# One layer of a hybrid S5 and sparse-attention encoder: the S5 scan moved to VectorE in runs, its output mixed before the key scores

### What is the reference?

```python
z = x @ w_in                                # u, q, k, v, iq, ik, iw, gates
# S5: complex diagonal recurrence over the frames, 32 groups of 64 states
h[t] = abar * h[t-1] + bbar @ u[t];  y = gelu(Re(c @ h) + d * u)
val, gate = split(y @ w_glu);  ssm_out = val * sigmoid(gate)      # the GLU
# DSA: the indexer chooses 256 keys for every query
score = sum_h(relu(iq_h @ ik / 8) * iw_h / 8 ** 0.5)     # visible keys only
sel = top_k(score, 256);  attn = softmax(q @ k[sel] / 8) @ v[sel]
mixed = (g_ssm * ssm_out + g_attn * (attn @ w_attn_proj)) @ w_out
# then LayerNorm, a mixture of 64 experts (6 per token), LayerNorm
```

### Which lines change?

The prompt's 128 blocks are scanned by VectorE: eight runs of 16 blocks advance together, then the ends of the runs are carried on, then each run is corrected by the powers of the step's factor. GpSimd keeps the eight sample blocks. Two index projections go before and between the products of B, four more behind them; the mixing of the S5 output follows, in four parts, with three projections and 48 scores between them. The other 72 scores stand between the matmuls of the first five GLU steps. The selection starts after those. Buffers are placed anew, and several loads and stores move to other places in their queues.

```diff
-SELECT = 49064
+RUN = 16
+NRUN = NJ // RUN
+SELECT = 46272
...
+        SCORES_Y = (4, 4, 8, 8)
+        SCORES_GLU = {0: (6, 5, 5), 1: (6, 5, 5), 2: (6, 4, 4), 3: (5, 4, 4), 4: (5, 4, 4)}
+        CACHED_KEYS_AT = 2
+        RELS, REST = (0, 1, 2), (3, 4, 5, 6, 7)
...
 (tensor)
+            z_index(0, EIGHT)
...
             for gp in range(GP):
-                b = claim(("b", gp), "b_ready")
+                b = claim(("b", gp), "b_by_vector" if gp % 2 else "b_by_scalar")
...
+                if gp == GP // 2 - 1:
+                    z_index(1, EIGHT)
...
+            turn_index(0)
+            for i in range(2, 6):
+                z_index(i, REST)
+                turn_index(i - 1)
...
+            for q4 in range(4):
+                mix(q4)
...
+                score(SCORES_Y[q4])
+                if q4 < 3:
+                    z_index(6 + q4, REST)
+                turn_index(5 + q4)
+                score(SCORES_Y[q4])
+                turn_y(q4)
...
                         filled(last, (key, d, c))
+                        score(count)
...
 (gpsimd)
-                scan((6, 6, 6, 6, 11, 13, 15, 18, HC)[i])
+                if i == 1:
+                    scan_sample()
...
 (vector)
+            def advance_runs(k):
+                prod = scr[:, 0:NRUN * 4 * GP].rearrange("p (s o i g) -> p s o i g", s=NRUN, o=2, i=2)
+                prev = runs[:, :, k - 1, :, :].rearrange("p s a g -> p s (a g)")
+                step(tt(prod.rearrange("p s o i g -> p s o (i g)"),
+                        a8[:].rearrange("p o i g -> p o (i g)").unsqueeze(1).broadcast_to([P, NRUN, 2, 2 * GP]),
+                        prev.unsqueeze(2).broadcast_to([P, NRUN, 2, 2 * GP]), ALU.mult))
+                hn = runs[:, :, k, :, :]
+                step(tt(hn, hn, prod[:, :, :, 0, :], ALU.add))
+                step(tt(hn, hn, prod[:, :, :, 1, :], ALU.add))
...
+            for k in range(1, RUN):
+                advance_runs(k)
...
+            for n in range(1, NRUN):
+                carry_end(n)
+            for n in range(1, NRUN):
+                correct_run(n)
+            dve.memset(slot[:], 0.0).then_inc(s("prompt_states"), 1)
...
-            CHOOSE_AFTER_SCORES, CHOOSE_GLU = 42, 8.2
-            for i in CHOOSING:
-                if i == NT - 1:
-                    await_bank(dve, ("cik", 3))
-                add_scores(i)
-            dve.memset(zeros, 0.0).then_inc(s("zeros_ready"), 1)
-            choose(CHOOSE_AFTER_SCORES)
+            CHOOSE_GLU = 8.6
+            for count in SCORES_Y:
+                add_scores(2 * count)
...
             for d in range(DK):
                 for c, (t0, n) in enumerate(TOK_CHUNKS):
+                    counts = SCORES_GLU.get(m, (0, 0, 0))
+                    add_scores(counts[0] + counts[1])
...
-                    choose(CHOOSE_GLU if m < 3 * DK - 2 else 0)
+                    add_scores(counts[2])
+                    if m >= max(SCORES_GLU):
+                        choose(CHOOSE_GLU)
                     m += 1
             choose(1e9)
```

More of the change, by code:

```diff
@@ L163, in layer_program @@
[L163 to L169, removed]
+        u2s = at(R + 4384, NG, BL, GC)
+        ba = at(41952, 2, GP, BL, GC)
+        bopT = at(32928, 2, GP, P)
+        xin = [at(32928 + i * DM, DM) for i in range(NT - 1)] + [at(46560, DM)]
+        zlag = at(47584, 16, 7 * GC)[0:GC]
+        kpad = at(8704, NG, BL, GC)[0:GC]
+        skip = at(13312, NG, GC)[0:GC]
@@ new lines, in layer_program @@
+        cst = at(14848, 2, 2, P)
+        u64 = at(46048, DS)
+        scr = at(12800, 1024)
+        a8k = at(14336, RUN, 2, 2, GP)
+        w_i = at(37280, DK, 584)
+        iqT = at(41952, 4, 4, P)
+        ikT = at(44000, KEYS)
+        zi = at(47136, 2, 640)
+        rel_a, rel_b = at(11392, 4, 512), at(29760, 4, 512)
+        cikd = at(13312, 16, P)
+        rtmp_i, rtmp_q = at(49440, 4, 10, 8), at(36800, 4, 10, 8)
+        y2 = at(13440, BL, P)
+        y2s = at(48416, BL, P)
+        yT = at(32928, 4, T)
@@ L171, in layer_program @@
         wgs = at(R, 2, 16, P)
         sg = at(R + 4096, 4, 384)
-        w_q = at(34816, DK, 768)
-        qT = at(41088, 4, T)
-        zq = at(45440, 2, 768)
+        w_q = at(37280, DK, 768)
+        qT = at(30400, 4, T)
+        zq = at(34752, 2, 768)
         kT = at(R, NKV, KEYS)
[L178 to L189, removed]
+        v_tm = at(46592, 25, P)
+        kdup = at(36288, 2, 256)
+        ckd = at(43424, 4, 256)
+        pr = [at(34752 + 2 * SEQ * j, 2, SEQ) for j in range(3)]
+        pr_s = [at(8704, 2, PAST + DEC), at(34752, 2, PAST + DEC)]
+        pT = at(40896, 2, 512)
@@ L344, in layer_program, with in_turn, take @@
                     score_no[i, c0, h] = len(score_no)
+        SCORES_Y = (4, 4, 8, 8)
+        SCORES_GLU = {0: (6, 5, 5), 1: (6, 5, 5), 2: (6, 4, 4), 3: (5, 4, 4), 4: (5, 4, 4)}
+        CACHED_KEYS_AT = 2
+        RELS, REST = (0, 1, 2), (3, 4, 5, 6, 7)
+        rel_at = lambda i, m: (rel_a if i < 6 else rel_b)[:, m % 4, :]
+        def in_turn():
+            left = list(score_no)
+            def take(n):
+                out_ = left[:n]
+                del left[:n]
+                return out_
+            return take
+        score_width = lambda i, c0: min(512, keys(i)[1] - c0)
+        last_score = lambda i: (i, score_keys(i)[-1][1], NH - 1)
         @block.tensor
@@ L418, in _, with z_index, turn_index @@
                 filled(last, ("bt", q4))
+            def z_index(i, pool):
+                r = rows(i)
+                if i == 0:
+                    pe.wait_ge(s("w_i_loaded"), 16)
+                for key, c0, n in (("iq", 0, 512), ("ik", 512, 72)):
+                    b = claim((key, i), "zi_ready", i + 1, pool=pool)
+                    for k in range(DK):
+                        last = mm(psum[0:r, b, 0:n], xT[:, k, tok(i)], w_i[:, k, c0:c0 + n],
+                                  start=k == 0, stop=k == DK - 1)
+                    filled(last, (key, i))
+            def turn_index(i):
+                r = rows(i)
+                pe.wait_ge(s("zi_roped"), i + 1)
+                b = claim(("ikT", i), "ikT_ready", pool=REST)
+                filled(tr(psum[:, b, 0:r], zi[0:r, i % 2, 512:640], ident[0:r, 0:r]), ("ikT", i))
+                if i in CHOOSING:
+                    b = claim(("iqT", i), "iqT_ready", pool=REST)
+                    for q in range(4):
+                        last = tr(psum[:, b, q * P:q * P + r], zi[0:r, i % 2, q * P:(q + 1) * P], ident[0:r, 0:r])
+                    filled(last, ("iqT", i))
+            EIGHT = tuple(range(8))
+            z_index(0, EIGHT)
+            pe.wait_ge(s("u2s_ready"), 16 * NJS)
+            b = claim("uts", "uT_ready")
+            for g in range(NG):
+                last = tr(psum[:, b, g * NJS:(g + 1) * NJS],
+                          u2s[0:NJS, g, :, :].rearrange("p t c -> p (t c)"), ident[0:NJS, 0:NJS])
+            filled(last, "uts")
             pe.wait_ge(s("uT_ready"), 9)
@@ L444, in _ @@
                             filled(last, ("k", q4, e))
[L447 to L456, removed]
@@ L469, in scores @@
-            def scores(i):
-                r = rows(i)
-                pe.wait_ge(s("ikT_ready"), i + 1)
-                if i == NT - 1:
[L473 to L497, removed]
@@ L498, in _ @@
-            turn_index(NT - 1)
-            scores(NT - 2)
-            scores(NT - 1)
-            pe.wait_ge(s("m_loaded"), 16 * BL)
[L504 to L537, removed]
+            next_scores = in_turn()
+            def score(count):
+                for i, c0, h in next_scores(count):
+                    r, n, e = rows(i), score_width(i, c0), h % 2
+                    if (c0, h) == (0, 0):
+                        pe.wait_ge(s("ikT_ready"), i + 1)
+                        if i == NT - 1:
+                            pe.wait_ge(s("cik_ready"), 4)
+                        pe.wait_ge(s("iqT_ready"), i - 1)
+                    b = claim(("s", i, c0, h), "rel_ready", pool=RELS)
+                    filled(mm(psum[0:r, b, 0:n], iqT[e * 64:(e + 1) * 64, i % 4, h // 2, 0:r],
+                              ikT[e * 64:(e + 1) * 64, keys(i)[0] + c0:keys(i)[0] + c0 + n],
+                              start=True, stop=True), ("s", i, c0, h))
@@ new lines, in _, with mix @@
+            turn_index(0)
+            for i in range(2, 6):
+                z_index(i, REST)
+                turn_index(i - 1)
+            def mix(q4):
+                for sample in (1, 0):
+                    r, j0 = (NJS, NJ + 1) if sample else (NJ, 0)
+                    for e in range(2):
+                        claim(("y", sample, q4, e), "y2s_ready" if sample else "y_ready", pool=REST)
+                    o = lambda g, e: psum[0:r, banks.at["y", sample, q4, e][0], g * P:(g + 1) * P]
+                    for g in range(4):
+                        for e in range(2):
+                            n = 2 * (4 * q4 + g) + e
```

(253 more changed lines are left out.)

145 lines of the change are left out of this document (30 added, 115 removed).

### What does the profiler show before the change?

The page is one execution under the profiler, slowest core; times in us unless marked ns, Lnnn a source line. Parts: engine busy times, 40 slices in busy tenths (PEclk is TensorE's granted clock), DMA queues, the critical chain, the costliest instruction groups (busy, mean ns, idle before and its releaser), DMA issues.

```text
span 2214.0 us, 24191 instructions
## 1 busy us (share of the span) xinstructions
PE 2064.6 (93%) x8178; PEld 1164.4 (53%) x8178; DVE 892.8 (40%) x2174; ACT 507.9 (23%) x1011; POOL 572.0 (26%) x964
## 2 busy tenths in 40 slices
PE   8999599999999999998999897999999999999990
PEld 6655256666665656555555454444444444444440
DVE  4204497989896540042155653111111111111115
ACT  2324443101024661031033100111111111111122
POOL 0078870010134000100122252222222222222224
PEclk9999799999999999999999998999999999999995
DMA  4160004111010002205311231899999999999995
GB/s 130 46 69 3 1 4 133 40 38 48 3 29 19 1 6 53 57 1 167 134 58 57 62 138 62 321 367 365 362 367 372 369 368 368 363 367 367 372 335 177
DMA packets 126738, 365.20 MB, mean 165 GB/s; under 512 B 30849, under 2 KB 78722, under 8 KB 108866
## 3 DMA queue, kind: packets, MB, share of 16 engines
q1 hardware_dynamic: 106066, 290.21, 35.3%
q0 software_dynamic: 20016, 72.88, 13.0%
q10 hardware_dynamic: 576, 1.05, 0.1%
HBM read 310.82 MB, written 53.04 MB: 164 GB/s over the span
## 4 chain that ended last, share of the span: by engine, by line
PE 82%; POOL 5%; DVE 3%; DMA 3%; ACT 3%; issue 2%; SPq 2%; POOLq 0%; DVEq 0%; ACTq 0%
PE psum L820 21%; PE psum L548 11%; PE psum L834 10%; PE psum L686 8%; PE psum L704 6%; PE psum L560 4%; ACT arena L1246 3%; PE psum L812 3%; PE psum L390 3%; PE psum L757 3%; PE psum L621 2%; PE psum L640 2%; PE psum L607 2%; PE psum L748 2%; SPq L859 2%
## 5 line engine op out<-in xcount | busy, mean ns | idle before, releaser
L1246 ACT ACTIVATE arena<-psum 128x256 f32<-128x256 f32 (+8 forms) x714 | 337.0, 500 | 1500.1 <-PE psum L820 445.0
L820 PE MATMUL psum<-arena 128*128 128x512 f32 x1088 | 480.2, 594 | 1.1 <-DVE arena L2007 1.1
L820 PEld LDWEIGHTS psum<-arena 128*128 128x128 f32 x1088 | 202.6, 191 | 230.5 <-issue 229.3
L1678 DVE TENSOR_SCALAR_CACHE_REDUCE arena<-arena 128x384 uint8<-128x384 f32 (+6 forms) x238 | 259.9, 1151 | 1.2
L834 PE MATMUL psum<-arena 128*128 128x512 f32 x544 | 244.8, 593 | 0.5 <-ACT arena L1246 0.5
L548 PE MATMUL psum<-arena 128*128 128x384 f32 (+1 forms) x768 | 235.8, 470 | 4.3 <-DMA arena<-in_w_glu 4.3
L2012 DVE TENSOR_TENSOR arena<-arena,psum 128x256 f32<-128x256 f32 x68 | 28.6, 421 | 454.4 <-ACT arena L1246 454.4
L1205 POOL TENSOR_TENSOR carry<-ones 1x1 f32<-1x1 f32 x135 | 52.1, 386 | 568.5 <-DVE arena L2021 521.1
L548 PEld LDWEIGHTS psum<-arena 128*128 128x128 f32 x768 | 146.6, 191 | 93.1 <-DMA arena<-in_w_glu 4.4
L686 PE MATMUL psum<-arena 128*128 128x384 f32 (+1 forms) x576 | 178.6, 473 | 5.9 <-DMA arena<-in_w_attn_proj 5.9
L834 PEld LDWEIGHTS psum<-arena 128*128 128x128 f32 x544 | 98.3, 191 | 98.7 <-issue 98.0
(11 more groups left out here) (269 smaller groups left out, 2422.3 us busy)
## 6 DMA issues: line engine op xcount, KB each, us to landing
arena<-in_w_exp_gu SPq DMA_DIRECT2D x69, 2048.0 KB, 8.9
arena<-in_w_exp_down SPq DMA_DIRECT2D x68, 1024.0 KB, 7.6
arena<-in_w_in SPq DMA_DIRECT2D x24, 512.0 KB, 4.5
arena<-in_x_prompt SPq DMA_DIRECT2D x10, 512.0 KB, 4.1
arena<-in_w_glu SPq DMA_DIRECT2D x16, 256.0 KB, 4.9
arena<-in_w_attn_proj SPq DMA_DIRECT2D x16, 256.0 KB, 4.5
arena<-in_w_out SPq DMA_DIRECT2D x1, 4096.0 KB, 13.0
x_d<-arena SPq DMA_DIRECT2D x8, 512.0 KB, 2.9
```

The lines of the kernel that those rows point to most:

```text
L820: last = mm(psum[:, 2, :], xgT[u][:, k, :], ewg[u][:, k, :], start=k == 0, stop=k == DK - 1)
L1246: return act.activation(dst, src, fn, **kw)
L1678: ins = ts(hits[g % 2][0:r, 0:n], score(i), thr[0:r, g:g + 1], None, op, ALU.add, accum_out=cnt[0:r, g:g + 1])
```

### How long did it take before?

| | |
|---|---|
| median of 3 runs | 2215.47 us (2215.3 to 2216.44) |
| profiled execution | 2216.15 us, span 2214.0 us |
| busy: TensorE, VectorE, ScalarE, GpSimd | 93%, 40%, 23%, 26% of the span |
| mean granted TensorE clock | 0.962 |
| first product of B to the GLU's start | 104.2 to 355.0 us |
| GLU on TensorE | 355.0 to 590.8 us |
| first mask of attention | 697.6 us |

### What happened to the run time?

Slower: a run takes 0.6% more time than it did.

The changed kernel takes 2229.71 us (median of 10 runs, 2226.59 to 2232.65) against 2215.39 us of the kernel before (10 runs). The ratio is 1.006, 95% interval 1.0049 to 1.0072: slower by 14 us. The profiled execution has a span of 2228.7 us, against 2214.0.

The account below looks back on a forecast made before the run. VectorE's selection was taken to bound the start of attention: starting near 358 us and lasting about 344, it ends at 702, 5 us after the old first mask, plus 1 us for a lower clock: 2221 us, range 2206 to 2236.

Parts of the forecast that it names:

- the end of the selection: On VectorE, before attention's first mask: it decides when attention may begin; forecast at 702 us, 5 us after the old first mask.
- The slack: Between the selection's end on VectorE (686.4 us) and the first mask (697.6) before the change: only 11 us.
- TensorE gains ahead of the GLU: TensorE before the GLU: the GLU starts near 270 us, 85 us earlier than its 355.0 before.
- The scan on VectorE: Scan ahead of the S5 mixing: 15 steps of about 1.8 us, 7 of 0.8, 7 of 2.7; some 52 us, states at 178.
- the 48 early scores: On TensorE between the scan's states and the GLU: 48 scores take 17 us.
- the transposes and stalls: On TensorE between the scan's states and the GLU: together 17 us.
- fuller GLU steps: Beside the selection: steps of 8.6 for 8.2 and two fewer empty ones shorten its course from 376 to about 344 us.
- When the selection starts: On VectorE: scores last until the fifth GLU step, so the selection starts near 358 us, not 311.
- The query and key projections: After the GLU, which was to end at 545 us instead of 591: these projections end near 648 us.
- The lower clock at the start of attention: TensorE waits some 50 us and may begin attention at a lower clock, worth another 1 us.
- The way to the other side: Mixing and scores at full clock without stalls: selection 343 to 687 us, attention 10 us earlier, 2205 us; chance of faster 0.28.

### Why was the prediction right in its direction, and where it was short?

The main cause of the 14 us is that VectorE's selection of the keys, which must end before attention's first mask, starts 63 us later than before, because its last scores now stand between the matmuls of the first five GLU steps. TensorE reaches attention 35 us earlier and then waits 52.4 us for VectorE. Two runs show it. With ten rounds of the selection left out the changed kernel took 2186.0 us, 44 us less, while the same cut in the kernel before changed nothing (ratio 1.0008, interval 0.9994 to 1.0022). With the late scores in two GLU steps instead of five, and no other change, it took 2206.0 us. Its profiled execution also reached the GLU 7.6 us earlier, ahead of anything that was edited, so some 21 to 24 us are the packing. The rest of the 63 us, that 72 scores now follow the mixing of the S5 output at all, is read from the traces and was not tried.

Point by point:

- That the end of the selection, not TensorE, would set the start of attention: right; this is the mechanism. The slack was read as 11 us before; after the change it is gone, and the mask follows the selection at once.
- That TensorE gains ahead of the GLU: right, and close in part by luck. The GLU was said to start near 270 us and started at 273.5, against 355.0 before. The scan on VectorE was put at 52 us with the states ready at 178; it took 48.8, and they were ready at 173.5, ahead of the matmuls that read them at 177.7. Behind those two errors cancelled: the 48 early scores, put at 17 us, kept TensorE busy for 27.8, and the transposes and stalls, also put at 17, took about 9.
- That fuller GLU steps shorten the course of the selection from 376 to 344 us: right, it measured 340.4.
- When the selection starts: said 358 us, measured 373.9. This is the step that was too small, and the reason why 2221 us was forecast and 2229.7 measured. Of the 16 us, 3.5 are the GLU's later start. The rest lies in the five shared steps: their scores were priced at the pace of the first, 384-wide ones alone (0.36 us each, from eight in 2.85 us, scaled by width to 0.5 us). The 72 kept TensorE busy for 44.5 us, 0.62 us each, so five steps took 98.6 us instead of some 88; and VectorE finished the last heads 1.8 us after the fifth step. The same 72 scores had kept TensorE busy for 45.1 us in the kernel before (238 to 305 us, in part at VectorE's pace), which was the nearer price. A course shorter by 4 us than said, and a stretch behind the mask shorter by 2 us than before, gave part of the 16 us back.
- The query and key projections were said to end near 648 us; the first logits began at 661.6. The GLU ended at 556.5 instead of 545, for its later start and the same 72 scores. That error cost nothing, since TensorE did not come last.
- The lower clock at the start of attention was priced at 1 us. That size was right. The clock fell to 0.51 in the wait and stood at 0.67 in the first 20 us of attention (0.78 there before), and VectorE's 50th mask came 60.9 us behind the first, against 59.5 before: 1.4 us, still 1.4 at the 100th. Between the 100th mask and the 136th, the last, the changed kernel was 3.7 us faster (33.1 us against 36.8), at a clock of 1.00 and 0.93 in two stretches against 0.92 and 0.91, so that the whole from the first mask to the end came out 2 us shorter than before. That gain was not forecast, and it hides the loss.
- The way to the other side was told as an earlier start of the selection (343 us, 2205 us in all). The changed kernel did not take that way. With the scores packed into two GLU steps it came to the same numbers (start 341.9, time 2206.0), but by packing and a GLU 7.6 us earlier, not by scores without stalls. So an earlier selection is worth what was said; that the numbers meet so closely is chance.

A gain of the change that the loss hides: before it, TensorE waited 30.7 us for rotated index projections on GpSimd, which also scanned 128 blocks; after it, 2.7 us. The first product of a scan step on GpSimd took 0.32 us with VectorE idle and 0.73 to 0.86 us while VectorE added scores. The Trainium skill, "GPSIMD Engine Reference", section "1. Specifications", says that GpSimd's SBUF interfaces are shared with VectorE, with contention when VectorE reads two SBUF inputs; the trace agrees, since adding scores is such an operation and the time rose by the factor 2.3 to 2.7 beside it.

### What carries over to other kernels?

When a change makes the busiest engine finish earlier, look for the engine whose work must also be done by then, and compute both ends: here TensorE gained 35 us, while VectorE had 11 us of slack and came 28 us later. Work that a long serial phase on another engine waits for belongs ahead of independent work on the busy engine, packed, even at the price of short stalls: the same 72 matmuls in two steps instead of five were worth some 21 to 24 us. A shorter version of the suspected phase, run in both kernels, tells in one pair how much of a change that phase hides.

### What was not expected of the hardware?

A score costs more than its width says, and the GLU matmuls beside it are not shown to be the reason. The first eight scores of the kernel before, 384 columns wide, took 0.36 us each; by that pace the 72 late ones, 448 columns wide on average, would take some 30 us. They kept TensorE busy for 45.1 us in the kernel before (no GLU matmuls between them, the later ones at VectorE's pace of some 0.83 us), for 44.5 us in groups between GLU matmuls, and for 48.8 us packed into two GLU steps. In the changed kernel the weight loads of these scores waited 12.9 us for ScalarE's relu:

```profile
L508 PEld LDWEIGHTS psum<-arena 64*64 64x64 f32 (+1 forms) x144 | 14.4, 155 | 27.6 <-issue 14.3 <-ACT arena L1280 12.9
```

That comes near the 14 us above the pace of the first eight. The change leaves the scores three banks of PSUM, the memory that matmuls write to (`RELS` in the diff; before, they took from all eight), so a fourth score must wait until the relu has read the first: in the first GLU step scores begin at 278.8, 279.3 and 279.8 us, the fourth at 280.7. Whether more banks would shorten the steps was not tried.

Time won by the shorter selection did not all arrive. The first mask came 51 us earlier, the end of the span 44 us. The profiles differ 250 to 350 us behind the first mask, where the sample's attention stands: the stretches of the changed kernel, then those of the kernel with the shorter selection.

```profile
964.32:1014.32 50.00, 48.01 (x323) 26.33 (x322) 25.27 (x88) 16.26 (x19) 2.98 (x3) 1.00 0.00 1
1014.32:1064.32 50.00, 44.03 (x327) 31.00 (x326) 12.82 (x43) 8.63 (x13) 2.57 (x3) 0.93 0.58 184
```

```profile
913.27:963.27 50.00, 48.06 (x287) 27.40 (x287) 23.21 (x83) 16.25 (x19) 2.99 (x3) 0.87 0.00 1
963.27:1013.27 50.00, 43.87 (x340) 29.50 (x337) 14.54 (x47) 7.94 (x12) 1.72 (x2) 0.86 0.52 169
```

With the same busy time the granted clock was 1.00 and 0.93 in the one and 0.87 and 0.86 in the other, and the next long run of matmuls began 336 us behind the mask in the one and 342 us in the other (1050.5 and 1005.7 us). So most of the 7 us go along with a lower clock there. The kernel before stood between them (0.92 and 0.91), so the changed kernel's clock is the high one as much as the other's is the low one. These are single executions, and why the clock differed was not tried; the runs of one kernel spread by 3 to 11 us.
